# One decoder layer on eight cores: feed-forward weights used whole in fp32 instead of as two halves, GpSimd left with constants

**Profiler page.** How to read it: one execution, slowest core, us unless ns; L and a number is a source line. 1 busy time by engine, 2 the same in 40 slices (tenths; PEclk the granted TensorE clock), 3 DMA queues, 4 the chain that set the end, 5 groups by cost and what they waited for, 6 DMA issues and landing times.

```text
span 390.0 us, 4766 instructions; the slowest of 8 cores (374.6 to 390.0 us)
## 1 busy us (share of the span) xinstructions
PE 314.6 (81%) x1741; PEld 237.9 (61%) x1741; DVE 290.3 (74%) x396; ACT 186.4 (48%) x305; POOL 176.5 (45%) x99
## 2 busy tenths in 40 slices
PE   0679999889999999929799987299877877847873
PEld 0468889286666899829798754156444544436652
DVE  2994591846566116995967888948999999999994
ACT  3732921622553752212122776458475666462753
POOL 0893003202522400824302239709878777876640
PEclk9999999965899999968899999579988989698777
DMA  7964614641243231630605679769976868574001
GB/s 168 268 257 137 215 55 142 179 167 54 91 154 127 90 110 53 219 105 5 212 10 164 212 219 310 276 168 345 329 263 216 258 219 277 179 252 161 1 2 28
DMA packets 19177, 65.29 MB, mean 167 GB/s; under 512 B 2249, under 2 KB 2571, under 8 KB 19087
## 3 DMA queue, kind: packets, MB, share of 16 engines
q1 hardware_dynamic: 19073, 64.72, 51.7%
q10 hardware_dynamic: 80, 0.26, 0.2%
HBM read 64.45 MB, written 0.26 MB: 166 GB/s over the span
## 4 chain that ended last, share of the span: by engine, by line
DVE 41%; PE 39%; issue 10%; ACT 7%; DMA 2%; SPq 0%; DVEq 0%; ACTq 0%
DVE weights_lo L960 11%; DVE act L1307 6%; PE ps L1397 4%; PE ps L1399 4%; PE ps L1398 4%; DVE ffn_conv L1292 4%; DVE conv L1056 3%; DVE conv L1052 3%; PE ps L1384 3%; ACT weights_hi L626 3%; PE ps L1626 2%; PE ps L1405 2%; PE ps L1406 2%; PE ps L1407 2%; PE ps L1541 2%
## 5 line engine op out<-in xcount | busy, mean ns | idle before, releaser
L514 POOL TENSOR_TENSOR weights_lo<-block,weights_hi 128x1024 fp32r<-128x1024 f32 x48 | 128.4, 2685 | 89.1 <-ACT weights_hi L626 88.6
L626 ACT ACTIVATE weights_hi<-block 128x1024 fp32r<-128x1024 f32 (+2 forms) x107 | 105.8, 1035 | 7.2 <-DMA block<-w_kd_d 2.2
L960 DVE TENSOR_TENSOR weights_lo<-block,weights_hi 128x1024 fp32r<-128x1024 f32 (+2 forms) x61 | 101.7, 1691 | 9.7 <-ACT weights_hi L626 9.5
L1397 PE MATMUL ps<-x_hi,weights_hi 128*128 128x264 f32 (+1 forms) x208 | 63.7, 306 | 15.9 <-DVE weights_lo L960 9.7
L1398 PE MATMUL ps<-x_lo,weights_hi 128*128 128x264 f32 (+1 forms) x208 | 61.7, 297 | 0.0
L1399 PE MATMUL ps<-x_hi,weights_lo 128*128 128x264 f32 (+1 forms) x208 | 61.6, 296 | 0.0
L1405 PE MATMUL ps<-weights_hi,x_hi 128*66 128x512 f32 (+2 forms) x120 | 51.8, 432 | 3.0 <-DVE x_lo L1255 2.2
L1397 PEld LDWEIGHTS ps<-x_hi,weights_hi 128*128 128x128 f32 (+1 forms) x208 | 40.5, 195 | 18.8 <-DVE weights_lo L960 9.4
L1406 PE MATMUL ps<-weights_hi,x_lo 128*66 128x512 f32 (+2 forms) x120 | 50.1, 418 | 0.0
L1407 PE MATMUL ps<-weights_lo,x_hi 128*66 128x512 f32 (+2 forms) x120 | 49.4, 411 | 0.0
L1398 PEld LDWEIGHTS ps<-x_lo,weights_hi 128*128 128x128 f32 (+1 forms) x208 | 40.8, 196 | 0.1
(11 more groups left out here) (263 smaller groups left out, 550.9 us busy)
## 6 DMA issues: line engine op xcount, KB each, us to landing
block<-w_up_d SPq DMA_DIRECT2D x44, 512.0 KB, 6.9
block<-w_dn_d SPq DMA_DIRECT2D x22, 512.0 KB, 5.1
block<-w_out_d SPq DMA_DIRECT2D x16, 512.0 KB, 4.5
block<-w_z_d SPq DMA_DIRECT2D x8, 512.0 KB, 5.3
block<-w_xs_d SPq DMA_DIRECT2D x8, 512.0 KB, 3.8
x<-x_t_d SPq DMA_DIRECT2D x8, 264.0 KB, 7.7
block<-w_uq_d SPq DMA_DIRECT2D x4, 512.0 KB, 6.0
block<-w_q_d SPq DMA_DIRECT2D x4, 384.0 KB, 10.9
```

The source lines that it names most:

```text
L514: pool.tensor_tensor(lower_of(SPLITS[j]), block_of(SPLITS[j]), whi[part_at(j)][:, 0:w].bitcast(F32), ALU.subtract).then_inc(s_lop, 1)
L626: sc.activation(whi[part_at(j)][:, 0:w], block_of(SPLITS[j]), ACT.Copy).then_inc(s_hi, 1)
L960: ve.tensor_tensor(lower_of(SPLITS[j]), block_of(SPLITS[j]), whi[part_at(j)][:, 0:w].bitcast(F32), ALU.subtract).then_inc(s_lov, 1)
L1397: mm(out, hi[:, w], xhi[:, k, c0:c1], start=k == 0, stop=False)
```

**Timings so far.**

- Time, median of 3 runs: 394.13 us (393.6 to 395.44)
- Profiled execution, slowest core (6): span 390.0 us; what lies around the span is taken as the median less it, 4.1 us
- The other cores' spans: 374.6 to 389.9 us
- Busy: TensorE, its weight loads: 314.6 us (81%), 237.9 us (61%)
- Busy: VectorE, ScalarE, GpSimd: 290.3 us (74%), 186.4 us (48%), 176.5 us (45%)
- Moved: 65.29 MB, mean 167 GB/s
- The chain that ended last: VectorE 41%, TensorE 39%, issue 10%, ScalarE 7%, DMA 2%

**Reference program.**

```
hn  = rms_norm(h, norm_mix_pre)
q_c, kv_c, k_pe, z, xbc, dt = split(hn @ w_in)
attn = MLA(q_c, kv_c, k_pe)            # 8 heads, causal, 528 keys
ssm  = Mamba2_SSD(z, xbc, dt)          # width-4 causal conv, 16 heads, state 128
h   = h + rms_norm(concat(rms_norm(attn), ssm) @ w_out, norm_mix_post)
hn  = rms_norm(h, norm_ffn_pre)
u   = causal_conv3(hn @ w_up) + bias   # w_up: 1024 x 5632, per-channel conv
g, v = split(u)
h   = h + rms_norm((silu(g) * v) @ w_down, norm_ffn_post)   # w_down: 2816 x 1024
```

**Patch.**

- The feed-forward's 66 blocks are no longer split. `up` and `down` are plain fp32 matmuls on the blocks as they land. ScalarE's uppers and the lowers of these blocks go, as do the splits of `x2` and of the activations.
- `up` has the weights stationary in pieces of 64 channels and `x2` (66 columns) moving; the two pieces of a 128-channel group write partitions 0 to 63 and 64 to 127 of one PSUM region. The result has channels on the partitions, so `u_copy` and `turn_u` go. The norm's factor is brought in ahead: h1 is multiplied with a diagonal matrix `r_diag` when it is turned.
- First taps of all four groups are on ScalarE (`first_taps`), the eight others on VectorE.
- `down` has 64 activation columns stationary; output columns 0 to 511 go to partitions 0 to 63 and 512 to 1023 to partitions 64 to 127, in two pieces of 256. The blocks of a chunk are multiplied one chunk behind `up`, in TensorE's loop; the stream has them in that order. The last sum of squares over the two halves is a small matmul with `pair_m`.
- GpSimd only makes constants. Its adds of squares, lower halves and products of the SSD part go to VectorE, `kv_hi` to ScalarE, the sum of the kv squares to TensorE (two matmuls more).
- Homes: 35 for feed-forward blocks (`FIRST`), among them the places of x, of the SSD buffers and of the upper halves. SP issues 17 of these blocks among the out blocks.

The diff, cut to its core:

```diff
-    + [(f"up{i}", D, True) for i in range(4 * UPC)]
-    + [(f"dn{j}", D, True) for j in range(KF)]
+    + [(name, D, False) for c in range(UPC + 1)
+       for name in [f"up{4 * c + i}" for i in range(4) if c < UPC] + [f"dn{2 * c - 2 + i}" for i in range(2) if c]]
...
-MORE = 5
+X_HOMES = 4
+MORE = 7
+HOMES = SLOTS + EXTRA + X_HOMES + MORE + PARTS
 FFN = AT["up0"]
-POOL_ACT = 8
-X2_BANKS = (6, 7, 0, 1)
-PIECES = ((0, 0, 512), (1, 512, 768), (5, 768, 1024))
-POOL_UPPER = ("up5", "up7")
+X2_BANKS = (6, 7)
+UP_BANKS = (4, 5, 2, 3)
+PIECES = ((0, 256), (256, 512))
...
+FIRST = (
+    [SLOTS + e for e in (0, 1, 5, 6, 2)]
+    + [SLOTS + EXTRA + x for x in range(X_HOMES)]
+    + [SLOTS + EXTRA + X_HOMES + x for x in range(6)]
+    + [SLOTS + e for e in (4, 7)] + [SLOTS + EXTRA + X_HOMES + 6, SLOTS + 3]
+    + [(FFN + x) % SLOTS for x in range(SLOTS)]
+    + [SLOTS + EXTRA + X_HOMES + MORE + (len([n for n, _, split in STREAM if split]) + x) % PARTS
+       for x in range(PARTS)]
+)
 def slot_at(i):
...
+    return i % SLOTS if i < FFN else FIRST[(i - FFN) % HOMES]
...
+            for i in range(FFN, FFN + 4):
+                load(i)
+            for i in range(AT["out2"], AT["out9"]):
+                load(i)
+            sp.wait_ge(*used("xs7"))
+            for i in range(FFN + 5, FFN + 9):
                 load(i)
             sp.wait_ge(s_M, 1)
...
+            load(FFN + 4)
+            for i in range(AT["out9"], AT["out13"]):
                 load(i)
...
+            sp.wait_ge(s_st, XT // 2)
+            for i in range(FFN + 9, FFN + 15):
                 load(i)
+            sp.dma_start(gain_b[:, :], gains[0:1, :].broadcast_to([WIN, D])).then_inc(s_gain, 16)
+            for h in range(2):
+                sp.dma_start(gain_l[h * OWN:(h + 1) * OWN, :],
+                             gains[1:2, h * BANK:(h + 1) * BANK].broadcast_to([OWN, BANK])).then_inc(s_gain, 16)
+            for i in range(AT["out13"], FFN):
+                load(i)
             sp.wait_ge(s_ydiag, GROUPS)
...
+            for i in range(FFN + 15, FFN + 17):
+                load(i)
             sp.wait_ge(s_yn, GROUPS)
...
+            for i in range(FFN + 17, len(STREAM)):
...
-            pool.wait_ge(s_kvsq, KKV)
-            pool.tensor_tensor(kvsq[:, 0, :], kvsq[:, 0, :], kvsq[:, 1, :], ALU.add).then_inc(s_kvsum, 1)
...
-            pool.tensor_copy(kv_hi[:, :, :], kv_t[:, :, :]).then_inc(s_kvhi, 1)
...
-            for b in range(POOL_ACT):
-                lower_upto(ffn_plan(b + 2, 2), 0)
-                pool.wait_ge(s_acthi, b + 1)
-                pool.tensor_tensor(act2[:, 2 * b:2 * b + 2, OWN:], act_f[b % 2][:, :, :],
-                                   act2[:, 2 * b:2 * b + 2, 0:OWN].bitcast(F32), ALU.subtract).then_inc(s_actlo, 1)
-            lower_upto(len(SPLITS) - 1)
...
+            def first_taps(b):
+                act.wait_ge(*used(f"up{4 * b + 3}"))
                 if b >= 2:
                     act.wait_ge(s_actf, b - 1)
...
+                src, dst = ps[:, UP_BANKS[b % 4], :], cv[b % 2]
+                for i in range(4):
+                    j = 2 * b + i % 2
+                    w, bias = ((vecf[:, 2, j:j + 1], vecf[:, FTAPS, j:j + 1]) if i < 2 else
+                               (vec[:, V_FW + 2 * CF + KF + j:V_FW + 2 * CF + KF + j + 1],
+                                vec[:, V_FB + KF + j:V_FB + KF + j + 1]))
+                    sc.activation(dst[:, i, :], src[:, i * WIN + 2:i * WIN + 2 + OWN], ACT.Identity, scale=w, bias=bias)\
+                        .then_inc(s_tap, 1)
+            for c in range(UPC + 1):
+                if c < UPC:
+                    first_taps(c)
+                if c:
                     b = c - 1
...
                     act.wait_ge(s_fconv, b + 1)
                     if b >= 2:
                         act.wait_ge(s_actf, b - 1)
                     sc.activation(th[b % 2][:, :, :], cv[b % 2][:, 0:2, :], ACT.Tanh).then_inc(s_fth, 1)
...
+            for k in range(1, KD):
...
+                ve.tensor_tensor(sqsum[:, :], sqk[0][:, :] if k == 1 else sqsum[:, :], sqk[k][:, :],
+                                 ALU.add).then_inc(s_sqadd, 1)
...
+            ve.tensor_tensor(acs_mov[:, :, :], over_h(upto[:, :]), over_l(smt[0:WIN, PAST, 32:48]), ALU.mult)\
+                .then_inc(s_amov, 1)
...
+            dve.wait_ge(s_kvhi, 1)
+            dve.wait_ge(s_kvturn, 1)
+            ve.tensor_tensor(kv_lo[:, :, :], kv_t[:, :, :], kv_hi[:, :, :].bitcast(F32), ALU.subtract).then_inc(s_kvlo, 1)
...
+                if r == 1:
+                    dve.wait_ge(s_decx, 1)
+                    ve.tensor_tensor(dec[:, :, :], dec[:, :, :], over_l(smt[0:WIN, PAST, 0:SH]), ALU.mult)\
+                        .then_inc(s_dec2, 1)
...
+                if m == 2:
+                    dve.wait_ge(s_ahi, 1)
+                    ve.tensor_tensor(attn_lo[:, :, :], attn_t[:, :, :], attn_hi[:, :, :].bitcast(F32), ALU.subtract)\
+                        .then_inc(s_alo, 1)
+                    ve.tensor_tensor(skip_d[:, :, :], over_h(ident[0:WIN, 0:WIN]), over_l(skip_b[:, :]), ALU.mult)\
+                        .then_inc(s_skipd, 1)
+                if m == 4:
+                    dve.wait_ge(s_skipd, 1)
+                    dve.wait_ge(s_decm, 1)
+                    ve.tensor_tensor(dec[:, :, :], dec[:, :, :], skip_d[:, :, :], ALU.add).then_inc(s_M, 1)
...
+            dve.wait_ge(s_rff, 1)
+            ve.tensor_scalar(r_diag[:, :], ident[0:WIN, 0:WIN], col(ST_TAIL + 5, WIN), None, ALU.mult)\
+                .then_inc(s_rdiag, 1)
...
+                src, dst = ps[:, UP_BANKS[b % 4], :], cv[b % 2]
+                dve.wait_ge(s_tap, 4 * b + 4)
+                for t in (1, 0):
+                    for i in range(4):
                         j = 2 * b + i % 2
...
+                        w = vecf[:, t, j:j + 1] if i < 2 else \
+                            vec[:, V_FW + t * CF + KF + j:V_FW + t * CF + KF + j + 1]
+                        ins = ve.scalar_tensor_tensor(dst[:, i, :], src[:, i * WIN + t:i * WIN + t + OWN], w, dst[:, i, :],
+                                                      ALU.mult, ALU.add)
                         if t == 0 and i == 3:
                             ins.then_inc(s_fconv, 1)
                         else:
...
+                a = act_t[:, 2 * b:2 * b + 2, :]
+                step(ve.scalar_tensor_tensor(a, th[b % 2][:, :, :], 1.0, dst[:, 0:2, :], ALU.add, ALU.mult))
...
+            pe.wait_ge(s_rdiag, 1)
+            for q in range(2):
+                for k in range(4):
+                    c = (4 * q + k) * P
+                    ins = mm(ps[:, X2_BANKS[q], k * WIN:(k + 1) * WIN], h1[:, c:c + P], r_diag[:, :], start=True, stop=True)
                 ins.then_inc(s_h1t, 1)
...
+            def up(c):
+                if c >= 4:
+                    pe.wait_ge(s_fconv, c - 3)
+                bank = UP_BANKS[c % 4]
                 for i in range(4):
...
+                    name = f"up{4 * c + i}"
+                    pe.wait_ge(*landed(name))
+                    w = block_of(name)
+                    if c == 0 and i % 2 == 0:
+                        pe.wait_ge(s_x2, i // 2 + 1)
                     for kk in range(2):
...
+                        for t in range(4):
+                            for h in range(2):
+                                c0 = kk * BANK + t * P + h * OWN
+                                ins = mm(ps[h * OWN:(h + 1) * OWN, bank, t * WIN:(t + 1) * WIN], w[:, c0:c0 + OWN],
+                                         x2[:, 2 * i + kk, :], start=i == 0 and kk == 0 and t == 0,
+                                         stop=i == 3 and kk == 1, skip_group_check=True)
                     ins.then_inc(s_used, 1)
...
+            def down(j, pieces):
+                pe.wait_ge(*landed(f"dn{j}"))
+                w = block_of(f"dn{j}")
+                for p in pieces:
+                    c0, c1 = PIECES[p]
+                    for h in range(2):
+                        ins = mm(ps[h * OWN:(h + 1) * OWN, p, 0:c1 - c0], act_t[:, j, :],
+                                 w[:, h * BANK + c0:h * BANK + c1], start=j == 0, stop=j == KF - 1)
+                return ins
+            for c in range(UPC + 1):
+                if c < UPC:
+                    up(c)
                 if c:
...
+                    pe.wait_ge(s_actf, c)
+                    if c < UPC:
+                        for j in (2 * c - 2, 2 * c - 1):
+                            down(j, (0, 1)).then_inc(s_used, 1)
+            last = (KF - 2, KF - 1)
+            for j in last:
+                ins = down(j, (0,))
+            ins.then_inc(s_down, 1)
+            for j in last:
+                down(j, (1,)).then_inc(s_used, 1)
+            pe.wait_ge(s_ysq2, 2)
+            for p in range(2):
+                ins = mm(ps[:, 2, 0:1], pair_m[:, :], col(ST_LAST + p), start=p == 0, stop=p == 1)
+            ins.then_inc(s_ysum, 1)
```

420 lines of the change are left out of this document (85 added, 335 removed).

**Outcome.** Run time went down by 7.5%.

| | before | changed |
|---|---|---|
| median of 4 runs each | 393.87 us | 367.77 us (362.91 to 387.21) |
| ratio | | 0.925, 95% interval 0.920 to 0.931 |
| profiled execution, slowest core | 390.0 (core 6) | 361.2 (core 3), its time 362.91 |
| median of the eight spans | 388.0 | 355.1 |
| first `up` matmul, median of the cores | 250.2 | 252.2 |

The change made the kernel 7.5% faster; 353.8 us was forecast, with a range of 336 to 389. Everything was won in the feed-forward and nothing ahead of it, where 14.3 us had been expected.

The account below looks back on a forecast made before the run. The kernel was taken as bound by making weight halves on VectorE and GpSimd, which block each other while TensorE waits. Feed-forward start 237.6, feed-forward 105.8, end 6.3 and 4.1 added to the span gave 353.8 us; range 336 to 389.

Parts of the forecast that it names:

- the load-bound rival: In up, weight loads come one by one at 55 ns, so up takes 77.4 us; total 372 to 389 us; chance 0.20.
- The change's own case: Whole kernel: the change works as predicted, with the two halves overlapping, and ends at 336 to 366 us; chance 0.59.
- Start: Squares of x at the kernel's beginning: without GpSimd's adds the sum is ready at 31 instead of 34.2 us, gain 3.
- 38 to 152: Stretch from 38 to 152 us, TensorE dense: added small work against two drawn-out instructions gone, gain 0, bounds -2 and +2.
- xs stage: Stretch from 152 us, xs tiles: at most 17.5 us of TensorE's idle time and low clock to win, gain 11.7.
- Output projection, second half: Second half of the out blocks: out13 to out15 queue behind six feed-forward blocks and the gains, loss 2.5 us, bounds 0 and 6.
- Residual: Between output projection and the feed-forward's first matmul: 8.3 us instead of 10.4, gain 2.1.
- Feed-forward, TensorE: Matmuls of up and down on two partition halves run two at a time: 42.2 and 19.0 us instead of 84.5 and 38.0.
- the serial one: Rival in the feed-forward: the two halves don't overlap at all, up 84.5 and down 38.0, 414 us in total; chance 0.17.
- the one in which loads stop for running matmuls: Rival in the feed-forward: loads cannot run under the other half's matmul, up 116 and down 28 us, total 434; chance 0.04.
- Feed-forward, waits: TensorE waits 2.3 us for the gate after each up chunk, ten times, and 1.1 at the last: 24.1 us.
- Clock: Feed-forward: half clock behind each of ten waits costs 17 us extra, with 0 as other end; the cold start 3.5.

Follow-up runs that it names:

- e9: Changed kernel with e8's lower halves on GpSimd, plus attn_lo, skip_d and the last decay product between them: median span 357.0 us, against 355.1 for the changed kernel.
- e8: Changed kernel with the lower halves of z3, z6, the eight xs and five out blocks back on GpSimd: median span 352.0 us, against 355.1.
- e6: Changed kernel with SP loading gains, then out13 to out15, then the six feed-forward blocks: median span 344.6 us, against 355.1.
- e5: Changed kernel with ScalarE and VectorE making out13's halves only behind the second group of ssm_t, ssm_hi and ssm_lo: median span 350.5 us, against 355.1.
- e3: Changed kernel with up running four matmuls to partitions 0 to 63, then four to 64 to 127, not in turn: 372.89 us, 0.946 of the kernel before.
- e7: Changed kernel with up running eight matmuls to the lower half of the partitions, then eight to the upper: 6.40 us a chunk, against 3.91.
- e4: Changed kernel with 128 stationary columns in one up matmul instead of two times 64: 443.39 us, against 394.36 for the kernel before.
- e2: Changed kernel with ScalarE's tanh of a chunk ahead of the next chunk's first taps: 346.52 us, ratio 0.880 to the kernel before.
- b1: Changed kernel with the edits of e6 and e2, and the two h1 copies issued behind rstd: median span 331.9 us, against 355.1.
- b4: b1 with the xs lower halves on GpSimd and out9, out10 issued ahead of two feed-forward blocks: 336.88 us, ratio 0.863 to the kernel before.

**Why the prediction was right or wrong.**

The start of the feed-forward was forecast 14.6 us too early and its length 8.8 us too long (core 6, by which all is compared; the slowest core, 3, starts 5.1 later still). The two errors partly cancelled, so that the time came nearer to the forecast than either part of it: that much is luck. Either error alone would have stayed in the range too, but the range was wide because it took in the load-bound rival. The change's own case ended at 366: the profiled execution, with 362.91 us, lies in it, the median of all four, 367.77, just above. By the prediction's own sign (a first `up` after 245; it came at 252) the stages ahead were read wrongly.

- **Start: right.** The sum of squares was multiplied at 31.2 us (31 forecast, 34.2 before). My count of VectorE's sixteen operations at 0.50 was loose: eight are of 0.77.
- **38 to 152: 0 was forecast, 3 came.** The first turned tile is 6.0 earlier, 3.0 of them from the start. The rest is put down to the clock: in 80 to 120 us core 6 had 0.74 before and 0.87 now, with 20.5 and 10.3 us at half clock. In the kernel before that tile stands between 139.7 and 152.8 on the eight cores, so I had taken a core's luck for the kernel's pace.
- **xs stage: the mechanism right, the gain too large.** 7.0 us came of 11.7. TensorE's idle time was forecast at 5.8 us, and 5.4 were measured (57.50 less 52.14); but the clock, counted as won in full, went from 0.89 to 0.94 only. And what stalled the stage was the burst (e9), not lower halves on GpSimd in general (e8).
- **Output projection, second half: this is the step that failed.** "out15 lands about 2.5 us too late. Loss 2.5, bounds 0 and 6." The loss was 13.6 us (3.1 in out a, 10.5 in out b). The cause, feed-forward blocks ahead of out blocks, was named; the size was not. I counted the six blocks ahead of out13 and not the backlog of nine that these found, and I let the late block delay only its own matmuls. e6 gives back 10.6 us in out b by the order of SP alone, and e5 3.3 by the order on ScalarE and VectorE. The failure of the first item is one of method: where all 16 engines are full, a block's landing is counted from the issue of the first block of the backlog, not from its own issue plus those just ahead. From 199.6 to 235.2 us fifteen blocks, the gains and out13 landed, 2.1 us for each 0.5 MB; even the whole backlog at 1.62 us would have put out13 at 227.
- **Residual: 8.3 forecast, 10.1 measured** (last out matmul's end to the first `up`, 10.4 before). The chain below (core 3) shows two things that the sum lacked: the two copies of h1, issued by ScalarE ahead of the square, and sixteen instructions of 230 ns at half clock, where I had counted eight.

```profile
250.44 0.54 ACTq L768
251.01 0.61 ACTq L768
251.67 1.16 ACT junk L770 x2
...
253.72 3.68 PE ps L1544 x16
```

- **Feed-forward, TensorE: right.** Forecast 42.2 and 19.0; 11 x 3.91 is 43.0, and 11 x 1.78 (277.19 to 278.97, `down` of one chunk) 19.6. Two at a time was the main bet (0.59), and e3, e7 and e4 show it to be the mechanism. The load-bound rival (7.0 us a chunk; its 55 ns for a load stand in no row), the serial one (7.7) and the one in which loads stop for running matmuls (10.5; its sum comes to 437, not 434) all fall with the 3.91. The last was the rule I had cited from the Trainium skill, TensorE: Matmul & The Clock Gate, The mechanism; here two column halves overlap, loads included, with equal rows, and the measurement decides.
- **Feed-forward, waits: right.** Ten of 2.3 forecast, nine of 2.24 and one of 2.74 measured (core 3), and e2 confirms the reason: a tanh behind taps that it does not need. The 1.1 us at the last chunk did not come: `down` ran at half clock there and covered the gate.
- **Clock: right in kind, too large.** 17 us were charged for ten half-clock stretches and 3.5 for the cold start. Six came, 10.2 us, and 2.1 (core 3; with 43.0, 19.6 and 22.9 of waits that is 97.8, and the core took 97.9). The row that put 2.3 us "at the first kind" was a threshold read from nine cases; the same wait of 2.24 falls on either side.
- **Transfers: right for the changed kernel** (at most 0.5 us once, in the wait of 2.74), and no longer right once the waits are gone (e2, b1, b4).
- **End: 6.3 forecast, 6.0 measured. What lies around the span:** 4.1 forecast, 1.7 measured (362.91 less 361.2). Subtracting one execution's span from the median of others had mixed two things.
